# Second Fourier steps singly inside the last products, and an earlier split of output tile 1

## The edit

The second steps of a slot no longer run behind its product in one burst. They are handed to the next product, which runs one of them behind each second of its eight groups of three matmuls. The table of steps moves some of them to other slots. In the output stage `mixed` is cut into `shares` and `mixed`; the shares of tile 1 and the split of tile 1 stand in the prologue, so that step 0 has no split and tile 1 is split ahead of tile 2's mixing.

```diff
@@ -255,7 +255,7 @@
 def fourier_steps():
 
     counts = {1: ((0, 1), (1, 1), (3, 1), (2, 1)), 2: ((0, 1), (1, 1), (3, 1), (2, 1)), 3: ((0, 2), (1, 2), (3, 1), (2, 2)),
-              4: ((0, 1), (2, 2)), 5: ((0, 2), (1, 2), (3, 2), (2, 2)), 6: ((0, 3), (1, 3))}
+              4: ((0, 1), (2, 3)), 5: ((0, 3), (1, 1), (3, 2), (2, 3)), 6: ((0, 4),)}
     steps = [("first", i) for i in range(2 * U_PIECES)] + [("second", i) for i in range(K_PIECES)]
     out = {(o, c): [steps.pop(0) for _ in range(n)] for o, xs in counts.items() for c, n in xs}
     assert not steps
@@ -576,7 +576,7 @@
                         ins = pe.matmul(ps_t[1][:, at:at + P], chan[:, part * P:(part + 1) * P], wf[:, c, :], start=True, stop=True)
                 ins.then_inc(setup_done, 1)
 
-            def product(j, c):
+            def product(j, c, seconds=()):
                 if j == 1 and c < 2:
                     pe.wait_ge(setup_out, 1)
                 elif runs(c, j):
@@ -589,7 +589,10 @@
                     for n, (a, b) in enumerate(((x_hi, w_hi), (x_hi, w_lo), (x_lo, w_hi))):
                         ins = pe.matmul(bank(c, j)[:, 0:WIDTH[c]], a[s][:, k, :], b[c][:, k, :],
                                         start=(k == 0 and n == 0), stop=(k == KC - 1 and n == 2))
-                ins.then_inc(mm_done[c], 1)
+                    if k == KC - 1:
+                        ins.then_inc(mm_done[c], 1)
+                    if k % 2 and k // 2 < len(seconds):
+                        transform("second", seconds[k // 2])
 
             def turn(j):
 
@@ -663,18 +666,22 @@
                     product(1, c)
 
             first_two()
+            waiting = ()
             for j in range(2, JOBS):
                 pe.wait_ge(lo_done, j + 1)
                 for c in order(j):
-                    product(j, c)
+                    product(j, c, waiting)
+                    steps = FILL.get((j - FIRST_OWN, c), ())
+                    waiting = tuple(i for kind, i in steps if kind == "second")
                     if c == 0:
                         before = max(i for i in range(j) if is_full(i))
                         turn(before)
                     if j == JOBS - 1 and c == 2:
                         turn(j)
                     if is_own(j):
-                        for kind, i in FILL.get((j - FIRST_OWN, c), ()):
-                            transform(kind, i)
+                        for kind, i in steps:
+                            if kind != "second":
+                                transform(kind, i)
 
 
 
@@ -1500,7 +1507,6 @@
     mm_done, y_done, chain, stored = S("mm_done"), S("y_done"), S("chain"), [S("stored0"), S("stored1")]
     n_d = len(DILS)
     LOADS = n_d + 2
-    LINKS = 11
     first = lambda t: t == 0
     early = lambda t: t < 2
     late = lambda t: t >= OWN_TILES - 2
@@ -1639,33 +1645,32 @@
                 if not late(t):
                     weights(t + 2)
                     first_term(t + 2, s)
-                if not last(t):
+                if not last(t) and t:
                     split(t + 1, 1 - s)
 
             weights(0)
             first_term(0, 0)
+            weights(1)
             split(0, 0)
-            weights(1)
             first_term(1, 1)
+            split(1, 1)
             tiles(step)
 
         @block.vector
         def _(dve):
-            def mixed(t, s):
-
-                links = t * LINKS
-                at = [0]
-
-                def link(ins):
-
-                    at[0] += 1
-                    ins.then_inc(chain, 1)
-                    dve.wait_ge(chain, links + at[0])
+            links = [0]
+
+            def link(ins):
+
+                links[0] += 1
+                ins.then_inc(chain, 1)
+                dve.wait_ge(chain, links[0])
+
+            def shares(t, s):
 
                 dve.wait_ge(rows_in[s], (t // 2 + 1) * 16 * LOADS)
                 by_pair = lambda x: x.rearrange("p i (a e) -> p i a e", e=2)
                 low = o[s][:, :, :, LOW_AT:]
-                heads = lambda i: o[s][:, i, :, 1:1 + PW].rearrange("p a (e w) -> p a e w", w=HD)
                 first_low = least[:, 0, :].rearrange("p (a e) -> p a e", e=2)
                 link(dve.tensor_tensor(first_low, low[:, 0, :, :], low[:, 1, :, :], ALU.min))
                 link(dve.tensor_tensor(first_low, first_low, low[:, 2, :, :], ALU.min))
@@ -1682,6 +1687,10 @@
                 link(dve.reciprocal(inv[:], total[:]))
                 dve.tensor_tensor(part[:], weight[:], inv[:].rearrange("p (a h) -> p a h", a=1).broadcast_to([P, n_d, NH]),
                                   ALU.mult).then_inc(share_done, 1)
+
+            def mixed(t, s):
+
+                heads = lambda i: o[s][:, i, :, 1:1 + PW].rearrange("p a (e w) -> p a e w", w=HD)
                 dve.wait_ge(share_done, t + 1)
                 spread = lambda i: (part[:, i, :].rearrange("p (a e w) -> p a e w", e=2, w=1)
                                     .broadcast_to([P, PAIRS, 2, HD]))
@@ -1692,7 +1701,6 @@
                 dve.wait_ge(acc_done, t + 1)
                 link(dve.tensor_tensor(term[0][:], term[0][:], acc[:], ALU.add))
                 dve.tensor_tensor(mix[s][:, 0:DA], term[0][:], gate[s][:, 0:DA], ALU.mult).then_inc(mix_done, 1)
-                assert at[0] == LINKS
 
             def split(t, s):
                 for j in range(2):
@@ -1712,15 +1720,20 @@
 
             def step(t, s):
                 if not late(t):
+                    shares(t + 2, s)
                     mixed(t + 2, s)
                 add_x(t, s, 0)
-                if not last(t):
+                if not last(t) and t:
                     split(t + 1, 1 - s)
                 add_x(t, s, 1)
 
+            shares(0, 0)
             mixed(0, 0)
+            dve.wait_ge(acc_done, 1)
+            shares(1, 1)
             split(0, 0)
             mixed(1, 1)
+            split(1, 1)
             tiles(step)
 
 
```

## What the kernel has to compute

```python
h = rmsnorm(x, norm_g)
q, k, v, g_attn, u, g_four = split(h @ w_in)          # 4*768 + 2*256 columns
q, k = rmsnorm(q, q_g), rmsnorm(k, k_g)               # per head, 12 heads of 64
for window, dil in ((128, 1), (512, 4), (2048, 16)):
    o_p, lse_p = dilated_window_attention(q, k, v, rel_bias, window, dil)
attn = einsum("pbsh,pbshd->bshd", softmax(lse over p), o) * silu(g_attn)
mixed = fftn(u as (B, S, 4, 64), axes=(1, 3), norm="ortho").real
four = einsum("bsgc,gce->bsge", mixed, w_four) * silu(g_four)
y = x + concat([attn, four]) @ w_out
```

## Baseline

| | |
|---|---|
| median of 3 runs | 1063.28 us (1060.95 to 1067.01) |
| profiled execution: its time / span of its slowest core (core 4) | 1060.78 us / 1059.0 us |
| spans of the 8 cores | 1040.8 to 1059.0 us |
| TensorE busy (matmul / weight load) | 980.2 us (93%) / 830.7 us (78%) |
| VectorE, ScalarE, GpSimd busy | 443.2, 440.3, 176.5 us |
| chain that ended last: TensorE / DMA / VectorE | 81% / 6% / 4% |
| of it the products of the projection, the second steps, the output products | 51%, 3%, 7% |

### Profiler output for the unedited kernel

One profiled execution on the slowest core, in us unless ns is written; L12 is line 12 of the kernel. 1 busy time (PEld: TensorE's weight loads), 2 busy tenths in 40 slices (PEclk: granted clock), 3 DMA queues, 4 the chain that ended last, 5 costly groups with the idle time before them and its releaser, 6 DMA issues.

```text
span 1059.0 us, 21042 instructions; the slowest of 8 cores (1040.8 to 1059.0 us)
## 1 busy us (share of the span) xinstructions
PE 980.2 (93%) x8506; PEld 830.7 (78%) x8506; DVE 443.2 (42%) x1376; ACT 440.3 (42%) x980; POOL 176.5 (17%) x239
## 2 busy tenths in 40 slices
PE   4999999999999999999899989998979888866998
PEld 2888888888888888888677778987868767754786
DVE  4722313232232223224554331104658756647771
ACT  5533323233233322333564442214768757654330
POOL 0000000000000000000123332212565655410000
PEclk9999999999999999999999998878889989887999
DMA  7655354552544333535976646354788779558652
GB/s 231 182 160 164 98 154 111 154 150 83 174 125 130 120 99 114 158 94 161 269 222 217 217 146 166 105 174 138 210 218 217 248 212 253 145 145 238 192 183 69
DMA packets 131804, 175.93 MB, mean 166 GB/s; under 512 B 12027, under 2 KB 95035, under 8 KB 131708
## 3 DMA queue, kind: packets, MB, share of 16 engines
q1 hardware_dynamic: 124796, 153.62, 49.4%
q0 software_dynamic: 6912, 20.98, 6.9%
HBM read 123.65 MB, written 50.91 MB: 165 GB/s over the span
## 4 chain that ended last, share of the span: by engine, by line
PE 81%; DMA 6%; DVE 4%; issue 4%; ACT 2%; SPq 1%; POOL 1%; ACTq 0%; POOLq 0%; DVEq 0%
PE p_ps L590 51%; PE a_ps_o L1376 7%; PE out_ps_y L1602 7%; PE a_ps_s L1337 5%; PE a_ps_t L1355 4%; PE p_ps_f L634 3%; DMA p_stage<-w_in 2%; PE p_ps_t L604 2%; DVE p_w_lo L934 2%; DVE p_x_lo L884 1%; DMA scratch_o<-a_o 1%; PE p_ps_f L618 1%; ACT p_x_hi L719 1%; DMA scratch_g<-p_g_out 1%; DMA p_x_t<-x_t 1%
## 5 line engine op out<-in xcount | busy, mean ns | idle before, releaser
L590 PE MATMUL p_ps<-p_w_hi,p_x_hi 128*128 128x512 f32 (+1 forms) x1016 | 376.9, 371 | 19.0 <-DVE p_w_lo L934 17.7
L590 PE MATMUL p_ps<-p_w_lo,p_x_hi 128*128 128x512 f32 (+1 forms) x1016 | 369.9, 364 | 0.0
L590 PE MATMUL p_ps<-p_w_hi,p_x_lo 128*128 128x512 f32 (+1 forms) x1016 | 369.7, 364 | 0.0
L590 PEld LDWEIGHTS p_ps<-p_w_hi,p_x_hi 128*128 128x128 f32 x1016 | 197.5, 194 | 54.4 <-issue 22.1
L590 PEld LDWEIGHTS p_ps<-p_w_hi,p_x_lo 128*128 128x128 f32 x1016 | 196.7, 194 | 30.2
L590 PEld LDWEIGHTS p_ps<-p_w_lo,p_x_hi 128*128 128x128 f32 x1016 | 197.5, 194 | 27.7
L1403 ACT ACTIVATE a_p<-a_p,a_o 128x192 f32<-128x192 f32 (+1 forms) x276 | 102.0, 440 | 33.3 <-DVE a_o L1450 33.3
L732 ACT ACTIVATE p_head_rows<-p_ps 128x512 f32<-128x512 f32 (+1 forms) x58 | 28.4, 490 | 208.9 <-PE p_ps L590 208.9
L897 DVE TENSOR_REDUCE p_sums<-p_head_rows 128x12 f32<-128x768 f32 x30 | 28.6, 953 | 187.2 <-ACT p_head_rows L732 186.8
L884 DVE TENSOR_TENSOR p_x_lo<-p_x_t,p_x_hi 128x1024 fp32r<-128x1024 f32 x39 | 47.7, 1222 | 131.8 <-ACT p_x_hi L719 131.5
L386 POOL DMA_DIRECT2D p_f_rows<-scratch_u x32 | 16.4, 523 | 513.2 <-DMA scratch_u<-p_u 489.9
(11 more groups left out here) (125 smaller groups left out, 1169.5 us busy)
## 6 DMA issues: line engine op xcount, KB each, us to landing
p_x_t<-x_t SPq DMA_DIRECT2D x39, 512.0 KB, 4.3
p_x_rows<-x_rows SPq DMA_DIRECT2D x39, 512.0 KB, 5.2
p_stage<-w_in SPq DMA_DIRECT2D x20, 512.0 KB, 7.2
a_k<-scratch_k SPq DMA_DIRECT2D x24, 360.0 KB, 6.6
scratch_k<-p_head_rows SPq DMA_DIRECT2D x22, 384.0 KB, 3.1
out_o<-scratch_o SPq DMA_DIRECT2D x21, 396.0 KB, 7.1
scratch_g<-p_g_out POOLq DMA_DIRECT2D x32, 256.0 KB, 3.0
a_v_low<-scratch_v SPq DMA_DIRECT2D x12, 520.0 KB
```

Of the source, the lines that this page charges most:

```text
L590: ins = pe.matmul(bank(c, j)[:, 0:WIDTH[c]], a[s][:, k, :], b[c][:, k, :], start=(k == 0 and n == 0), stop=(k == KC - 1 and n == 2))
```

## Expected

The prediction took TensorE to bound both the Fourier part and the output stage; 1063.3 us less 18 (Fourier clock) and 4.5 (output stage) gave about 1041 us, range 1032 to 1066 us.

## Measured

New time over old: 0.9921, so faster.

The kernel with the change takes 1056.03 us (median of 11 runs) against 1062.12 us before (11 runs on the same chip); the ratio is 0.9921, with a 95% interval of 0.9896 to 0.9945. By the ratio that is about 8 us less, where 22 had been forecast; the two medians lie 6.1 us apart. Ratios, and means over the cores, leave out executions in which the cores of one die were disturbed; medians are of all.

The account below looks back on a forecast made before the run.

Parts of the forecast that it names:

- The bound and the cause of the lost clock: Whole kernel: TensorE bounds, busy 93% of the span; Fourier part: back-to-back second steps drop the clock to 0.50 after every burst.
- The strongest way to a slower kernel: Fourier part: clock falls at first single step, stays 0.50; 51 us of work takes 102, kernel near 1080; slower 0.17.
- About 18 of 20.2 us come back: Fourier part: with single steps between product matmuls the clock mostly holds, regaining about 18 of 20.2 us lost over 88 us.
- What is added is small, perhaps 1 us: End of the Fourier part: the last steps are emptied later, perhaps 1 us ahead of the last turn.
- The output stage, 4 to 5 us: Output stage: split ahead of mixing removes the 3.57 us gap and 1.81 us of slow clock; net 4 to 5 us.
- Tile 1's products cover the later mixing: Output stage: tile 2's mixing ends perhaps 1.5 us later, which tile 1's 12 us of products cover.
- some 0.5 us for the shares of tile 1: Output stage: tile 1's shares ahead of tile 0's split cost some 0.5 us.
- The sum: Whole kernel: 1063.3 - 18 - 4.5 = about 1041 us, from the Fourier part and the output stage.

## Looking back

### Why the prediction was wrong

Two steps of the prediction failed: it took the clock loss of one of the worst cores for that of the kernel, and it held the later emptying of the last second steps to be nearly free. In the mean of the cores 15.3 us are missing, 7.2 measured where 22.5 were forecast; the first step accounts for 6.4 of them and the second for 5.9.

- **The bound and the cause of the lost clock: right.** The prediction said that bursts of second steps bring TensorE's clock down and that single steps between matmuls of a product would keep it. After the change the clock was 1.00 on all cores in the stretch that holds the second steps, and over the 88 us for which it had been 0.77 to 0.90 by core it was 0.97 to 1.00. With the steps in bursts again, at their new places, it was 0.75 to 0.88. The strongest way to a slower kernel, a clock that stays at half speed through the mixed stretch, did not happen.
- **"About 18 of 20.2 us come back": mis-sized.** The 20.2 us were read on the profile's slowest core and taken for the kernel's. On that core the stretch from the last first step to the first attention score did fall by 18.3 us, from 108.9 to 90.6. But four of the eight cores had lost only 8.8 us, and the mean stretch fell by 11.6 us, from 102.5 to 90.9. The time is that of the slowest core, and once the slowest had been helped, others set it: the profiled slowest core went from 1059.0 us on core 4 to 1055.5 on core 3, which had a slow attention stage of 203.8 us between its first and last value product, where the mean is 194.0. In the profile before, the slowest core lay 9.0 us above the mean of the cores; over ten executions with the change it lay 8.8 us above on average. So the time moved with the mean of the cores, not with the loss of the worst one.
- **"What is added is small, perhaps 1 us": failed.** The emptying of the last second steps did not only come later: ScalarE stood in it while the heads of the sixth own tile waited in PSUM, turned by 689.5 us and taken out at 699.3, and the loads for attention wait for the store of these heads. They began 14.6 us ahead of the first attention score instead of 28.0, the projection's last stores queued behind them, and attention's first copies waited for the last of these stores, that of the gate rows. From the first score to the first value product it took 18.6 us instead of 12.7. The cause of these 5.9 us is this order on ScalarE: with the heads taken out ahead of the emptying, and nothing else changed, that stretch took 12.8 us. The kernel then took 1041.45 us, 0.9774 of the kernel before (0.966 to 0.9888), against 0.9921 with the change as it was; the two ratios come from two chips, and of their difference only the 5.9 us are shown to be the order's. That 1041.45 us comes near the forecast is no support for it: it is another kernel, on a chip where the kernel before took 1069.83 us.
- **The output stage, 4 to 5 us: right in size on the cores, not seen in the time alone.** The stretch from the first to the last output matmul fell from 92.4 to 88.2 us in the mean, and to 87.6 with the output part of the change alone. In the time of the kernel that part alone could not be seen (ratio 1.0025, interval 0.9959 to 1.0092); in its profile the two slowest cores had a granted clock of 0.81 or 0.50 from 543 to 702 us, for which no cause is shown. "Tile 1's products cover the later mixing" did not hold: on all eight cores tile 2 now waits for its split, for 1.0 to 2.4 us, where tile 1 had waited 3.6 to 5.3. On core 3 the slow half moved with the wait, from tile 1 to tile 2, which takes 7.33 us where tile 1 took 7.41 on the slowest core before.
- **The sum.** In the mean of the cores: 1.7 later at the last first step, - 11.6, + 5.9, + 1.0 in the rest of attention and up to the first output matmul, - 4.2, together - 7.2 us (1050.0 to 1042.8). Of the 1.0, 0.5 stands between the last value product and the first output matmul, where the prediction had put some 0.5 us for the shares of tile 1. The 1.7 and the other 0.5 stand in stretches whose instructions the change leaves as they were, and no run shows a cause for them. The measured ratio of 0.9921 is 8.4 us of 1062.12.

### What to carry to other kernels

Where thin matmuls bring the clock down, read the loss on every core before pricing it: the slowest core of one execution shows its own share, and the time goes to the next slowest core. When work is moved later on one engine, follow the in-order programs of the engines that drain it: whatever stands behind the drain moves later too, and here that was the one store on which the next stage's loads hung. A stretch that gets shorter also leaves less time for loads to hide in: here a start 21 us or more ahead of the next stage was enough, and one 15 us ahead was not.

### What the runs showed of the hardware

- The clock fell while TensorE was busy without a gap: two second steps in a row, fp32 matmuls of 26 columns for 3.65 us, ran at 1.00, and the products behind them at 0.50. Single steps of 1.86 us with at least six matmuls of a product between them, spread over 59 us, stayed at 1.00 on all cores.
- The same program lost between 0.10 and 0.23 of the clock over the same 88 us on different cores of one execution, and the stretch that holds the bursts ranged from 97.6 to 108.9 us by core. The Trainium skill (TensorE: Matmul & The Clock Gate, Part 1, What's actually happening) says that the gate's watch runs freely and does not start anew with a kernel; a spread between cores that run one program agrees with that, though no run here isolates it.
- In two of the profiles two cores had a third granted clock, 0.81, beside 1.00 and 0.50: cores 2 and 3 from 543 us on with the output part alone, cores 0 and 1 from 719 us on with the bursts at their new places. The other two cores of the same die had means of 0.94 to 1.00 in windows of 13 to 30 us in which these two stood at 0.81. No run shows what brought it.
- Issuing a DMA took longer right behind other loads: two stores of 128 KB held the issuer for 4.99 us where the value loads had been issued from 2.9 us ahead of them (the DMA engines were busy for 0.89 of 712 to 724 us), and for 1.13 to 1.28 us where these loads had gone out 7.1 to 9.3 us ahead (0.44 and 0.51 of the like windows).
